# Sample tokens' state space model run as a background generator, and the first half's mixer end handed out at rate 1.0

### What is the reference?

```python
# one layer; y_s, the sample group, goes through the same steps as y_p with its own state
y_p = macaron_half_ffn(y_p, *ffn1)                  # x + 0.5 * SwiGLU(RMSNorm(x))
q, k, v, u = split_projection(rmsnorm(y_p, mix_norm[i]), w_in[i])
attn = swa_prompt(q, k, v, rel_bias, sinks[i])      # window of 128
ssm, s_re, s_im = s5_block(u, x0, *ssm_w)
y_p = y_p + jnp.concatenate([attn, ssm], axis=-1) @ w_out[i]
y_p = macaron_half_ffn(y_p, *ffn2)
...
def s5_block(u, x0, ...):
    bu = einsum('blgc,gpc->blgp', ug, b_bar)        # "z" in the kernel
    bu = bu.at[:, 0].add(lam_bar * x0)              # sample: carried state x0
    _, xs = lax.associative_scan(combine, (a, bu), axis=1)
    y = real(einsum('gcp,blgp->blgc', c_mat, xs)) + d_skip * uf
    y = gelu(y); y = y * sigmoid(y @ w_glu + b_glu)
```

### Which lines change?

The sample tokens' part of the state space model is no longer run ahead of the prompt's chains in half 1. It is put on the list of background generators and stepped once per slot while the chains run. Its z products use PSUM banks 6 and 7 in place of 4 to 7, two row groups at a time; each group of products waits for the pair before it. Its scratch is the norm's tile rt_s in place of part of hB_s. Its z products and the first part of its output products are cut in two steps each. The prompt's output products wait until it has ended (`samp_busy`). The rate at which the mixer's end of half 0 is handed out goes from 1.35 to 1.0.

```diff
-        tail = Stream(self.mix_tail(half), 1.35 if half == 0 else 2.0)
+        tail = Stream(self.mix_tail(half), 1.0 if half == 0 else 2.0)
...
         else:
-            yield from self.ssm_sample_z(free)
+            self.post.append(self.ssm_sample(free))
+            self.post_slot = self.slot_no
+            self.samp_busy = True
...
             if pr % 4 == 3:
-                while self.no_y:
+                while self.no_y or self.samp_busy:
                     yield None
                     self.tick()
                 self.post.append(y_gen(kt))
...
-    def ssm_sample_z(self, free):
+    def ssm_sample(self, free):
...
+        zp = self.psr[6] + self.psr[7] + [self.t_ssm, self.tok_u[(3, 4)]]
         for kt in range(4):
-            for r in range(2):
-                for s in range(4):
-                    for pl in range(4):
-                        rows = slice(32 * pl, 32 * pl + 32)
-                        b = 4 + pl
-                        o = 32 * kt + 16 * r
-                        zt[pl] = self.mm(self.ps[b][:, o:o + 16], ...,
-                                         waits=(self.psr[b] + [self.t_ssm, self.tok_u[(kt, 4)]]) if s == 0 and r == 0 else [],
-                                         signal=(s == 3 and r == 1 and kt == 3))
-        w = self.hf[1][:, 0:5120].bitcast(F32)
-        q = [w[:, 1024 + 256 * i:1280 + 256 * i]... for i in range(4)]
+            for pp in (0, 2):
+                for r in range(2):
+                    for s in range(4):
+                        for pl in (pp, pp + 1):
+                            rows = slice(32 * pl, 32 * pl + 32)
+                            b = 6 + pl % 2
+                            o = 128 * (pl // 2) + 32 * kt + 16 * r
+                            zt[pl] = self.mm(self.ps[b][:, o:o + 16], ...,
+                                             waits=zp if s == 0 and r == 0 else [], signal=(s == 3 and r == 1))
+                zp = [zt[pp], zt[pp + 1]]
+            if kt % 2 == 1:
+                yield
+        q = [self.rtt[:, 256 * i:256 * i + 256]... for i in range(4)]
...
-        yield None
+        yield
         ys = self.ps[6][:, 0:256].rearrange("p (k l b) -> p k l b", k=4, l=4)
         for kt in range(4):
             for l in range(4):
...
+            if kt % 2 == 1:
+                yield
...
-        yield 0.6
+        self.samp_busy = False
```

More of the change, by code:

```diff
@@ L1125, in ssm_sample_z @@
         zt = {}
+        zp = self.psr[6] + self.psr[7] + [self.t_ssm, self.tok_u[(3, 4)]]
         for kt in range(4):
-            for r in range(2):
-                for s in range(4):
-                    for pl in range(4):
-                        rows = slice(32 * pl, 32 * pl + 32)
-                        b = 4 + pl
-                        o = 32 * kt + 16 * r
-                        zt[pl] = self.mm(self.ps[b][:, o:o + 16], self.BzR[rows, kt, s, r, :, :].rearrange("p g q -> p (g q)"),
-                                         self.uS[kt][rows, s, HN:HN + 16], s == 0, s == 3,
-                                         waits=(self.psr[b] + [self.t_ssm, self.tok_u[(kt, 4)]]) if s == 0 and r == 0 else [],
-                                         signal=(s == 3 and r == 1 and kt == 3))
-        w = self.hf[1][:, 0:5120].bitcast(F32)
-        q = [w[:, 1024 + 256 * i:1280 + 256 * i].rearrange("p (a b) -> p a b", a=16) for i in range(4)]
+            for pp in (0, 2):
[5 more added lines that the diff above has]
+                            o = 128 * (pl // 2) + 32 * kt + 16 * r
+                            zt[pl] = self.mm(self.ps[b][:, o:o + 16], self.BzR[rows, kt, s, r, :, :].rearrange("p g q -> p (g q)"),
+                                             self.uS[kt][rows, s, HN:HN + 16], s == 0, s == 3,
+                                             waits=zp if s == 0 and r == 0 else [], signal=(s == 3 and r == 1))
+                zp = [zt[pp], zt[pp + 1]]
+            if kt % 2 == 1:
+                yield
+        q = [self.rtt[:, 256 * i:256 * i + 256].rearrange("p (a b) -> p a b", a=16) for i in range(4)]
         x0r, x0i = self.x0[:, :, 0, :], self.x0[:, :, 1, :]
@@ L1142, in ssm_sample_z @@
         t_c = self.cp(self.XbS[:], self.x0[:], waits=[self.t_x0])
-        yield 0.5
-        t = self.tt(q[0], x0r, L4r, mul, waits=free)
+        t = self.tt(q[0], x0r, L4r, mul, waits=self.rt_rd[0] + self.rt_rd[1])
         t = self.tt(q[1], x0i, L4i, mul, waits=[t])
@@ L1153, in ssm_sample_z @@
         for pl in range(4):
-            zv = self.ps[4 + pl][:, 0:128].rearrange("p (k r b) -> p k r b", k=4, r=2)
+            o = 128 * (pl // 2)
+            zv = self.ps[6 + pl % 2][:, o:o + 128].rearrange("p (k r b) -> p k r b", k=4, r=2)
             self.tt(xv[:, :, pl, 0, :], zv[:, :, 0, :], qv[0][:, :, pl, :], add, waits=[t, zt[pl]])
             ta = self.tt(xv[:, :, pl, 1, :], zv[:, :, 1, :], qv[2][:, :, pl, :], add)
-            self.psr[4 + pl] = [ta]
+            self.psr[6 + pl % 2] = [ta]
+        self.rt_rd = [[ta], [ta]]
         self.out_toks.append(P.dma('sp', self.dram["st_s"], self.x0[:], self.slot("d_st2"), waits=[ta]))
-        self.samp_tok = ta
-        yield None
+        yield
         ys = self.ps[6][:, 0:256].rearrange("p (k l b) -> p k l b", k=4, l=4)
```

### Where does the old version spend its time?

The page is one execution under the profiler, slowest core; times in us unless marked ns, Lnnn a source line. Parts: engine busy times, 40 slices in busy tenths (PEclk is TensorE's granted clock), DMA queues, the critical chain, the costliest instruction groups (busy, mean ns, idle before and its releaser), DMA issues.

```text
span 1285.2 us, 21439 instructions; the slowest of 8 cores (1274.6 to 1285.2 us)
## 1 busy us (share of the span) xinstructions
PE 1222.4 (95%) x7709; PEld 663.8 (52%) x7790; DVE 669.7 (52%) x1357; ACT 395.6 (31%) x687; POOL 121.6 (9%) x212
## 2 busy tenths in 40 slices
PE   5999999999999899999899899999998999999997
PEld 1444444445564466655446443344454556666666
DVE  3467755462586358743541286668743453332226
ACT  3435211642224422233342113441243332101123
POOL 2112110110000000010100000000011000110000
PEclk9999999999999999999999999999999999999999
DMA  8778844462443245344452253344345235764443
GB/s 196 141 147 182 163 79 68 73 105 43 91 95 70 35 75 99 70 68 67 69 91 40 60 108 55 69 81 99 65 79 88 50 82 117 138 116 73 67 97 141
DMA packets 46423, 117.35 MB, mean 91 GB/s; under 512 B 7720, under 2 KB 12232, under 8 KB 46032
## 3 DMA queue, kind: packets, MB, share of 16 engines
q0 software_dynamic: 27792, 80.79, 38.9%
q1 hardware_dynamic: 18528, 35.18, 8.8%
HBM read 183.39 MB, written 15.37 MB: 155 GB/s over the span
## 4 chain that ended last, share of the span: by engine, by line
PE 83%; DVE 7%; issue 4%; ACT 4%; DMA 2%; DVEq 0%; SPq 0%; ACTq 0%; POOLq 0%
PE ps L217 74%; PE psy L217 8%; ACT rt_s L221 2%; DVE hA_s L227 1%; ACT L221 1%; DMA xT_s<-xT 1%; DVE xT_s L227 1%; DMA wf<-wgu 1%; DVE hB_s L227 1%; DVE hA_s L224 1%; ACT sg_s L221 1%; DMA wm_s<-wout 1%; DVE hB_s L224 0%; DVE rt_s L224 0%; DVE rt_s L227 0%
## 5 line engine op out<-in xcount | busy, mean ns | idle before, releaser
L217 PE MATMUL ps<-hB_s,wf 128*128 128x384 bf16 (+1 forms) x2112 | 329.1, 317 | 3.1 <-ACT sg_s L221 1.8
L217 PE MATMUL ps<-hA_s,wf 128*128 128x512 bf16 x1339 | 305.4, 386 | 11.8 <-DVE xT_s L227 3.9
L221 ACT ACTIVATE sg_s<-ps 128x512 f32<-128x512 f32 (+3 forms) x286 | 148.9, 535 | 509.0 <-PE ps L217 423.2
L217 PE MATMUL ps<-aT_s,wf 128*128 128x512 bf16 (+4 forms) x1607 | 299.9, 341 | 3.7 <-DVE xT_s L227 2.1
L224 DVE TENSOR_TENSOR aT_s<-ps,sg_s 128x512 bf16<-128x512 f32 (+2 forms) x220 | 130.5, 596 | 297.4 <-PE ps L217 247.6
L217 PEld LDWEIGHTS ps<-hB_s,wf 128*128 128x128 bf16 x2112 | 205.9, 98 | 123.3 <-issue 6.3
L217 PEld LDWEIGHTS ps<-aT_s,wf 128*128 128x128 bf16 x1628 | 154.4, 98 | 141.7 <-issue 16.8
L217 PEld LDWEIGHTS ps<-hA_s,wf 128*128 128x128 bf16 x1376 | 135.3, 99 | 176.6 <-issue 24.3
L227 DVE SCALAR_TENSOR_TENSOR xT_s<-ps,xT_s 128x384 f32<-128x384 f32 (+4 forms) x188 | 108.0, 577 | 173.2 <-PE ps L217 172.7
L83 POOL DMA_DIRECT2D wf<-wgu x87 | 46.4, 533 | 661.5 <-PE ps L217 634.4
L221 ACT ACTIVATE hB_s<-xT_s 128x384 bf16<-128x384 f32 (+3 forms) x104 | 47.4, 476 | 82.3 <-DVE xT_s L227 82.3
(11 more groups left out here) (177 smaller groups left out, 831.3 us busy)
## 6 DMA issues: line engine op xcount, KB each, us to landing
wf<-wgu POOLq DMA_DIRECT2D x87, 512.0 KB, 6.1
wf<-wd POOLq DMA_DIRECT2D x59, 352.0 KB, 4.9
scr_tab<-hB_s SPq DMA_DIRECT2D x8, 512.0 KB, 7.4
hA_s<-scr_tab SPq DMA_DIRECT2D x16, 256.0 KB, 4.4
hB_s<-scr_tab SPq DMA_DIRECT2D x16, 256.0 KB, 3.8
yT<-xT_s SPq DMA_DIRECT2D x8, 512.0 KB, 4.4
xT_s<-xT SPq DMA_DIRECT2D x4, 768.0 KB, 6.5
aT_s<-win POOLq DMA_DIRECT2D x12, 256.0 KB, 14.2
```

The source lines that it names most:

```text
L217: return self.P.op('pe', lambda e: e.matmul(out, lhsT, rhs, start=start, stop=stop, skip_group_check=skip), waits=waits, signal=signal)
L221: return self.P.op('act', lambda e: e.activation(out=out, in_=in_, func=func, **kw), waits=waits)
```

### How fast was the old version?

| | us |
|---|---|
| median of 3 runs | 1285.89 |
| range of the runs | 1284.39 to 1286.25 |
| the profiled execution's own time | 1286.74 |
| its span on the slowest core (core 0) | 1285.2 |
| spans of the 8 cores | 1274.6 to 1285.2 |
| TensorE matmul busy, core 0 | 1222.4 (95%) |
| VectorE busy | 669.7 (52%) |
| ScalarE busy | 395.6 (31%) |
| mean granted TensorE clock, by core | 0.990 to 0.993 |

### What was expected?

TensorE was taken to bound the kernel, matmuls filling 95% of the span, so only its idle time could be won. Sum: 1285.9 - 3 (rate) - 2.5 (issue gap) + 1.7 (new waits), about 1282 us, range 1277.5 to 1286.

### Faster or slower?

Change in run time: -0.41%.

The change makes the kernel faster by 0.41%: 1279.27 us (median of 5 runs, 1278.32 to 1281.04) after 1285.89 us (median of 5 runs, 1284.39 to 1286.25). The ratio is 0.9959, with a 95% interval of 0.9946 to 0.9972. In microseconds that is 5.3 by the ratio and 6.6 by the medians.

What follows compares the result with a forecast made beforehand.

Steps and rivals of the forecast that it cites:

- the rate: Turn from FFN 1 to FFN 2: handing out half 0's mixer end at 1.0 wins about 3 of 3.9 us waiting.
- the sample part: Sample tokens' products in half 1: 2.5 us back from an issue gap, 1.5 to 2 us more for new waits.
- The mechanism of the rate: End of FFN 1: norm sums four slots later, three norm products instead of nine between last evacuations, the rest ahead of TensorE.
- seven new waits: Sample tokens' z products: PE waits for its own pair, at least 0.18 us each; with halved row groups 1.5 to 2 us.
- the earlier start of the prompt's chains: Half 1: chains start some 25 us earlier, but their output waits through the attention stage anyway; given nothing.
- The way to slower: Late norm factor and sixteen norm products (11 us) hold up FFN 2's first tiles, then the input projection's norm: 1289 us.
- the estimate of 2 us: End of FFN 1: the norm's factor comes some 2 us before the last down group ends.

### Why was the prediction right, and where its terms were off?

**The outcome and its cause.** The kernel went from 1285.89 to 1279.27 us (ratio 0.9959, 0.9946 to 0.9972), where 1282 us was forecast, in a range of 1277.5 to 1286. That it came out this near is in part luck: the gain forecast for the rate was 3 us too small and that for the sample part 0.8 us too large. The main cause is the lower rate at which the first half's mixer end is handed out: it takes norm products of VectorE from ahead of the last evacuations of FFN 1, on which the first products of FFN 2 wait for their PSUM banks. With the rate alone changed the kernel took 1280.45 us, ratio 0.9953 (0.9937 to 0.9969); with the sample part alone changed it took 1284.86 us, ratio 1.0000 (0.9990 to 1.0011), beside 1286.28 us for the kernel before in the same session.

**The mechanism of the rate was right.** The forecast said that the norm's sums would come with two down groups behind them, that three norm products would stand between the last evacuations instead of nine, and that the rest, on VectorE behind them, would keep ahead of TensorE. All of that is in the trace: 22 down matmuls behind the sums, 3 products ahead of the last evacuation and 13 behind it. One wait of 0.92 us is left, where waits of 1.87 and 2.01 us stood. A kernel that kept the old rate but held all 16 norm products back behind the evacuations had nearly the same gain (1281.50 us, ratio 0.9959, 0.9942 to 0.9975), which shows that the place of those products was the cost.

**The size of this term was off by half.** The forecast gave the rate about 3 us, out of the two waits of 3.9 us together. It counted only time in which TensorE stood still, and of that it left out a third wait of 0.62 us, for weights, just ahead of the two. From the last down matmul of FFN 1 to the norm sums of the other half, the cores took 14.0 us before and 8.0 after, 6 us less. The step that failed is that nothing was put down for the matmuls behind the waits, as if they took what they take elsewhere. In fact TensorE's granted clock was 0.50 for 5 us after the waits, 12 matmuls of 512 columns in 5.00 us; the 29 matmuls of the two first groups took 8.98 us before and 6.42 us after. With 22 filler matmuls in the wait, and nothing else changed, the clock stayed at 1.00, the stretch took 11.5 us, and the kernel was faster (ratio 0.9984, 0.9973 to 0.9996) in spite of the added work. That splits the 6 us: 2.5 for the clock, 3.5 for the waits. The forecast's own evidence had the row that tells it: 8.98 us for 29 matmuls is 0.31 each, above the 0.22 that they need at full clock.

**The sample part was forecast at 0.8 us faster and gave nothing.** The forecast took 2.5 us back from a gap of 3.25 us in which TensorE waited for nothing shown, and paid 1.5 to 2 us for seven new waits among the sample tokens' z products and for doing them with half the row groups at a time. Both sides were too small. The gap went, and with it a stretch of half clock behind it: on core 7 the gap was 3.89 us and the FFN's matmuls lost 2.05 us more. The z products took 3.1 us more, twice the low end of the forecast: six of the waits cost time, 1.5 us together, and the halved row groups cost 1.6 us. And the earlier start of the prompt's chains, which was given nothing, cost something: their z products made TensorE wait 1.35 us where it had not waited. On two cores the 16 matmuls behind that wait ran partly at half clock, 5.31 us for 3.63. The whole stretch from the first z product to attention took 62.28 us before and 62.19 after in the median of the cores. This account is read from the traces, and no run took its terms apart; that the chains are late because they now share VectorE with the sample tokens' work is a guess. What the runs do show is the sum: with the sample part alone changed, the ratio is 1.0000.

**The way to slower did not come.** The forecast's strongest way to slower was that the late norm factor, and sixteen norm products behind the last down groups, hold up FFN 2 and the other half's norm. The factor was ready at 633.65 us (633.02 + 0.63), 2.2 us before the last down group ended, as the estimate of 2 us had it. Thirteen products stood behind the last evacuation and ran to 646.0 us, but TensorE waited for none of them, since it used a slice more slowly than VectorE made one, and the other half's norm products, which started at 648.4 us, found VectorE free.

### What carries over to other kernels?

On an engine that works in order, an evacuation that frees a PSUM bank has to be written ahead of work that has slack; look at what stands between the last evacuations of one stage and the first matmuls of the next. A wait of TensorE of a few microseconds may cost more than its length: compare the time of the matmuls behind it with the same matmuls elsewhere, and look at the granted clock there before pricing the wait. A gap that is removed is a gain only if the work put in its place brings no waits of its own, so add up the whole stretch between two fixed points instead of the gap.

### What did the runs show of the hardware that was not expected?

Nearly idle for 5.3 us (0.80 us busy, in pieces), TensorE was granted half its clock for the 5 us after, on core 0 of the kernel before. Single waits are less clear. With all norm products held back, one wait of 1.4 us left the clock at 1.00 on seven cores, while 1.40 us and then 0.81 us more, with one matmul between, was followed by a granted clock of 0.64 over the next 4 us on the eighth. But in the kernel after, the wait of 1.35 us for a chain was followed by 16 matmuls in 5.31 us on two cores (0 and 5), and on five others by the same matmuls at full clock (on core 4 matmuls ahead of the wait were the slow ones). So the same wait may or may not cost the clock, and one core's trace does not tell.

The 128 tiny output products of the sample tokens, started within 1.0 us, were followed by 3.2 to 4.1 us, by core, without an instruction on TensorE and without a wait that the trace shows; the same products in two lots of 64 with FFN groups between left no such gap. On each of five cores of the kernel before that were looked at (0, 1, 2, 4 and 7), the DMA queue that moves instructions carried one packet of 0.02 MB inside this gap. That TensorE stood still for want of instructions would fit, but no run here tests it.

The z products of two row groups into one PSUM bank, each group waiting for the pair before it, cost 0.24 to 0.26 us of idle time per wait. The Trainium skill, page "PSUM — Partial Sum Buffer", section "PSUM bank collisions raise a hardware error", says that row tiles may not write one bank at the same time and that software has to keep them apart; these waits are the price of that here, and no run here shows what happens without them.
